# Spreading token rows by 32-row groups of TensorE, and moving the spreads, a permutation and the gelu in the order of work

### Which function is being tuned?

```
def peer(h, w_q, keys, u, v):
    q = (hb @ w_q).reshape(PEER_BLOCK, PEER_HEADS, 2, PEER_DQ // 2)
    s = jnp.einsum('thid,ikd->thik', q, keys)
    s1, i1 = lax.top_k(s[:, :, 0], PEER_TOPK)
    s2, i2 = lax.top_k(s[:, :, 1], PEER_TOPK)
    cand = s1[..., :, None] + s2[..., None, :]
    sc, ci = lax.top_k(cand, PEER_TOPK)
    e = i1[ci // 16] * N_KEYS + i2[ci % 16]
    g = jax.nn.softmax(sc, axis=-1)
    act = jax.nn.gelu(jnp.einsum('thkd,td->thk', u[e], hb)) * g
    return jnp.einsum('thk,thkd->td', act, v[e])
```

### Which lines change?

The four tokens of a spread lie in one group of 32 partitions. A spread now reads only these 32 rows of the token tile and of the identity, and spreads of different groups, two or four of them, are issued in turns. The four first spreads stand ahead of the three later outputs instead of behind the scores of the third query chunk. The first permutation stands between the two halves of the third query chunk. On ScalarE, the copies of later queries come behind the gelu of their batch instead of ahead of it.

```diff
@@ front_order
     yield "PS", 1
+    yield "SPREAD", (0, 1, 2, 3)
     for h, t in OUT_LATER:
         yield "OUT", (h, t)
+    yield "PERM", 0
     yield "PQ0", 2
     yield "PS", 2
-    yield "PERM", 0
-    for u in range(4):
-        yield "SPREAD", u
     yield "PQ0", 3
@@ expert_order
             yield "DOTS", t, b
-            for u in range(len(quads)):
-                if first[u] // BATCH == b + 1:
-                    yield "SPREAD", t, u
+            us = tuple(u for u in range(len(quads)) if first[u] // BATCH == b + 1)
+            if us:
+                yield "SPREAD", t, us
             for _ in range(QUERIES[b] if t == 0 and b < len(QUERIES) else 0):
                 yield "PQ", None, QUERY_ORDER[m]
                 m += 1
-            for u in range(2) if b == NB - 1 and t < T - 1 else ():
-                yield "SPREAD", t + 1, u
+            if b == NB - 1 and t < T - 1:
+                yield "SPREAD", t + 1, (0, 1)
             yield "SUM", t, b
-            for u in range(2, 4) if b == NB - 1 and t < T - 1 else ():
-                yield "SPREAD", t + 1, u
+            if b == NB - 1 and t < T - 1:
+                yield "SPREAD", t + 1, (2, 3)
...
+def gelu_first():
+    held = []
+    for step, t, i in expert_order():
+        if step == "PQ":
+            held.append((step, t, i))
+            continue
+        yield step, t, i
+        if step == "SUM":
+            yield from held
+            held = []
+    assert not held
@@ ScalarE
             take_scores(0, 1)
+            take_spread(0, (0, 1, 2, 3))
             for i in range(3):
                 take_out(i)
...
             deviation(1)
-            take_spread(0, 0)
             act.wait_ge(S["x_added"], 6)
             deviation(2)
-            for u in range(1, 4):
-                take_spread(0, u)
             take_queries(3)
             take_scores(0, 3)
             norm2_act_take(K, act, (1, 2))
-            for step, t, i in expert_order():
+            for step, t, i in gelu_first():
@@ TensorE
-            def spread_out(t, u):
-                r, a = spreads(t)[0][u]
-                tok = 32 * a + 4 * r
+            def spread_out(t, us):
+                quads = [spreads(t)[0][u] for u in us]
+                assert len({a for _, a in quads}) == len(us)
                 for c in range(2):
-                    name = ("spread", t, u, c)
-                    K.wait_bank(pe, name)
+                    for u in us:
+                        K.wait_bank(pe, ("spread", t, u, c))
                     for g in range(4):
-                        mm = nc.tensor.matmul(K.bank(name)[32 * g:32 * g + 32, :], K.ident[:, tok + g:tok + g + 1].to_broadcast([P, 32]),
-                                              K.h2(t)[:, c * 512:(c + 1) * 512], start=True, stop=True)
-                    K.full(mm)
+                        for u, (r, a) in zip(us, quads):
+                            rows, tok = slice(32 * a, 32 * a + 32), 32 * a + 4 * r + g
+                            mm = nc.tensor.matmul(K.bank(("spread", t, u, c))[32 * g:32 * g + 32, :],
+                                                  K.ident[rows, tok:tok + 1].to_broadcast([32, 32]),
+                                                  K.h2(t)[rows, c * 512:(c + 1) * 512], start=True, stop=True)
+                            if g == 3:
+                                K.full(mm)
...
             scores(0, 1)
+            spread_out(0, (0, 1, 2, 3))
             for h, t in OUT_LATER:
                 out(h, t)
             K.wait_weights(pe, ("big", W_PQ + 2))
+            K.wait_bank(pe, ("perm", 0, 0))
             K.wait_bank(pe, ("pq0", 2))
-            queries(2, (0, 1, 2, 3))
+            queries(2, (0, 1))
+            permute(0, 0, False)
+            queries(2, (2, 3))
             K.wait_taken(pe, ("pq0", 2))
             scores(0, 2)
-            permute(0, 0)
-            for u in range(4):
-                spread_out(0, u)
```

More of the change, by code:

```diff
@@ L293, in plan @@
             for c in range(2):
-                G.add(("spread", 0, i, c), "act")
+                for u in i:
+                    G.add(("spread", 0, u, c), "act")
     acc = [G.held[b] for b in ACC]
@@ L304, in plan @@
             for c in range(2):
-                G.add(("spread", t, i, c), "act")
+                for u in i:
+                    G.add(("spread", t, u, c), "act")
         if step == "SCORES":
@@ L1993, in soft, with take_spread @@
                 nc.scalar.activation(some, some, ACT.Exp).then_inc(S["soft_exp"], 1)
[L1995 to L2003, removed]
-                for c in range(2):
-                    name = ("spread", t, u, c)
-                    K.wait_full(act, name)
-                    K.took(nc.scalar.copy(spread_h[:, SPREAD_PLACES[place], c * 512:(c + 1) * 512], K.bank(name)[:, :]), name)
+            def take_spread(t, us):
+                before = sum(len(spreads(x)[0]) for x in range(t))
+                for c in range(2):
+                    for u in us:
+                        if c == 0 and before + u == 0:
+                            act.wait_ge(S["h_ready"], T + 1)
+                        if c == 0 and before + u == 4:
+                            act.wait_ge(S["h_ready"], 2 * T)
+                        place, old = spread_places()[before + u]
+                        if c == 0 and old:
+                            act.wait_ge(S["dot_done"], old)
+                        name = ("spread", t, u, c)
+                        K.wait_full(act, name)
+                        K.took(nc.scalar.copy(spread_h[:, SPREAD_PLACES[place], c * 512:(c + 1) * 512], K.bank(name)[:, :]), name)
             act.wait_ge(S["x_added"], 2)
@@ L2082, in out, with permute @@
                 K.full(mm)
-            def permute(t, i):
+            def permute(t, i, ready=True):
                 name = ("perm", t, i)
-                K.wait_bank(pe, name)
+                if ready:
+                    K.wait_bank(pe, name)
                 pe.wait_ge(S["perm_in"], 1 + PARTS.index((t, i)))
```

### Where does the old version spend its time?

One profiled execution on the slowest core, in us unless ns is written; L12 is line 12 of the kernel. 1 busy time (PEld: TensorE's weight loads), 2 busy tenths in 40 slices (PEclk: granted clock), 3 DMA queues, 4 the chain that ended last, 5 costly groups with the idle time before them and its releaser, 6 DMA issues. The chain is left out here.

```text
span 3565.4 us, 41638 instructions
## 1 busy us (share of the span) xinstructions
PE 2740.5 (77%) x15518; PEld 1284.6 (36%) x15518; DVE 2081.4 (58%) x4857; ACT 849.5 (24%) x1940; POOL 978.7 (27%) x868
## 2 busy tenths in 40 slices
PE   7999889999766555565589998999997666556554
PEld 4555656564312111111155456555652121111110
DVE  4975641156696676555469566311576967865554
ACT  1126630022322111111111266300223221111111
POOL 0000410014544454444300005000144444444442
PEclk8999999999988777867689999999999886777777
DMA  5231542339999999999942315323499999999997
GB/s 219 104 111 63 189 157 112 146 147 388 395 418 417 421 418 417 421 418 417 399 172 98 116 67 200 157 94 132 191 409 398 417 420 421 421 415 421 421 418 306
DMA packets 135068, 1022.30 MB, mean 287 GB/s; under 512 B 15297, under 2 KB 17025, under 8 KB 25293
## 3 DMA queue, kind: packets, MB, share of 16 engines
q0 software_dynamic: 110592, 805.36, 54.8%
q1 hardware_dynamic: 20400, 201.50, 14.9%
q10 hardware_dynamic: 3872, 12.78, 1.1%
HBM read 1015.48 MB, written 4.10 MB: 286 GB/s over the span
## 5 line engine op out<-in xcount | busy, mean ns | idle before, releaser
L2370 DVE CUSTOM_DVE_ANT_0 arena<-arena 128x1024 f32<-128x1024 f32 x768 | 924.8, 1224 | 512.5 <-DMA arena<-in_experts_dram,arena 509.4
L1964 POOL DMA_INDIRECT arena<-in_experts_dram,arena x768 | 872.3, 1136 | 1242.5 <-PE bank L2178 895.7
L2178 PE MATMUL bank<-arena 128*32 128x512 f32 x3072 | 586.2, 903 | 713.6 <-DVE arena L2382 713.6
L2007 ACT COPY arena<-bank 128x512 f32<-128x512 f32 x544 | 317.7, 587 | 929.0 <-PE bank L2103 858.3
L2178 PEld LDWEIGHTS bank<-arena 128*32 128x32 f32 x3072 | 103.1, 140 | 1084.6 <-DVE arena L2382 864.7
L2103 PE MATMUL bank<-hn,consts 128*32 128x512 f32 x2240 | 331.3, 721 | 0.0
L883 DVE SCALAR_TENSOR_TENSOR arena<-arena,vec 128x399 f32<-128x399 f32 (+1 forms) x576 | 315.3, 622 | 0.0
L987 PE MATMUL bank<-hT,arena 128*128 128x384 f32 x896 | 294.8, 492 | 10.0 <-PEq L646 10.0
L1669 PE MATMUL bank<-hT,arena 128*128 128x384 f32 x768 | 255.7, 487 | 0.0
L2103 PE MATMUL bank<-arena,consts 128*32 128x512 f32 x2112 | 250.3, 614 | 2.1 <-DVE arena L2323 2.1
L987 PEld LDWEIGHTS bank<-hT,arena 128*128 128x128 f32 x896 | 172.3, 193 | 130.3 <-issue 14.7
(11 more groups left out here) (273 smaller groups left out, 2975.5 us busy)
## 6 DMA issues: line engine op xcount, KB each, us to landing
arena<-in_w_big_dram SPq DMA_DIRECT2D x84, 2048.0 KB, 8.8
arena<-sums_scratch ACTq DMA_DIRECT2D x24, 512.0 KB, 4.7
arena<-in_experts_dram,arena POOLq DMA_INDIRECT x768, 15.1
arena<-mod_scratch SPq DMA_DIRECT2D x8, 1024.0 KB, 12.2
arena<-in_w_uq_dram SPq DMA_DIRECT2D x6, 768.0 KB, 4.9
arena<-in_w_ukv_dram SPq DMA_DIRECT2D x2, 1024.0 KB, 4.8
arena<-in_h0T_dram SPq DMA_DIRECT2D x2, 1024.0 KB, 5.6
out_new_state_dram<-arena SPq DMA_DIRECT2D x8, 256.0 KB, 3.5
```

The costliest lines, as they stand in the source:

```text
L1964: nc.gpsimd.indirect_dma_start(row(k), None, io["experts"], bass.IndirectOffsetOnAxis(ap=ei[:, t % 2, column(t, n):column(t, n) + 1], axis ...
L2007: K.took(nc.scalar.copy(spread_h[:, SPREAD_PLACES[place], c * 512:(c + 1) * 512], K.bank(name)[:, :]), name)
L2178: mm = nc.tensor.matmul(K.ps[ACC[c]][32 * a:32 * a + 32, :], Z[:, j % 2, a, 28 - 4 * r:60 - 4 * r], rw[:, D + c * 512:D + (c + 1) * 512], ...
L2370: nc.vector.tensor_tensor_reduce(out=U_rows, in0=U_rows, in1=spread_h[:, SPREAD_PLACES[spread_places()[n_use][0]], :], scale=1.0, scalar=0 ...
```

### How long did it take before?

| what | before |
|---|---|
| median of three runs | 3566.01 us (3560.93 to 3566.21) |
| span of the profiled execution | 3565.4 us |
| busy TensorE / VectorE / ScalarE / GpSimd | 77% / 58% / 24% / 27% of the span |
| indirect gathers | 768, 805.36 MB, 54.8% of the 16 transfer engines' span |
| all spreads on TensorE (L2103) | 331.3 us in 2240 records and 250.3 us in 2112 |
| spread copies on ScalarE (L2007) | 544, 317.7 us, mean 587 ns |
| mean granted TensorE clock | 0.880 |

### What did the forecast say?

Each layer was taken as bound by its transfers from the first expert row on. 6 us ahead of that row, 5 from the holes and 1 from later spreads made 12 us: 3554 us, 8 times in 10 between 3545 and 3564.

### Faster or slower?

New time over old: 0.9932, so faster.

The changed kernel takes 3542.26 us (median of five runs, 3535.32 to 3544.54), the kernel before 3566.21 us (median of five, 3560.93 to 3569.57). The ratio is 0.9932, 95% interval 0.9921 to 0.9943, so the change saves about 24 us, 20 to 28. The execution that was profiled took 3535.32 us (span 3533.0), the fastest of the five.

What follows compares the result with a forecast made beforehand.

Steps and rivals of the forecast that it cites:

- The earlier first gather: Ahead of each layer's first expert row: the permutation comes at about 772.5 instead of 775.60 us, 3 us earlier per layer.
- the loss in the stretch behind the first gather: Behind each layer's first rows: holes where no buffer is free cost 1.8 and 4.6 us; 5 us expected to go.
- two short holes behind the first batch: At 804 to 808 us layer 1 loses 1.8 us, at 2572 to 2580 layer 2 loses 4.6; most should go.
- another microsecond or two: Later spreads shorten a busy TensorE and may close this much more; counted as 1 us in the sum.
- The gelu behind the copies: Behind layer 2's first batch: VectorE waited 10.50 us for gelu, which stands behind spread copies and a query copy.
- The other spreads inside the saturated part should change nothing: Where transfers already run full, the remaining spreads in the new form should neither gain nor lose time.
- The way to a slower end: Ahead of the outputs: spreads cost 7 us, permutation 2 us later per layer; 3570 us if holes stay. Slower overall: 0.07.

### Why was the prediction right about the front and wrong about the size?

The prediction was 12 us of gain, 3554 us, range 3545 to 3564; the kernel became 24 us faster, 3542.26 us, below the range. The direction and the places were right, the size of one term was not.

- **The earlier first gather: right.** Forecast were 3 us for each layer, from spreads of 2 to 2.5 us ahead of the outputs and a permutation behind half of the third query chunk. Measured are 2.9 and 3.4 us, and the four first spreads took 2.42 us. It takes both parts: with the new order and spreads over all 128 rows, the first gather came 1.5 to 4.3 us later than before in the two kernels that have this form (39.8 to 42.3 us after the start of the routing, against 38), since four such spreads took 7.07 us.
- **The step that failed: the loss in the stretch behind the first gather was put at about 6 us for both layers, and the change took 24.5 us out of it** (12.7 and 11.8 us from the first gather to the layer's last addition, the gather stretch, by the traces). The mechanism, row buffers that come free late behind the gelu, was right; the term was sized too small. The prediction read the loss off the idle share of the transfers in two short holes behind the first batch (1.8 and 4.6 us), expected 5 us of them to go, and gave the later stretches "another microsecond or two", since it held each layer to be bound by its transfers from the first row on. But of the six 20 us stretches behind the hole in layer 1 four moved 383 to 405 GB/s and the last 349, where a full one moves 420. Against 420 GB/s, 140 us of layer 1 lacked 11.5 us of transfer before and 0.7 us after. Only 3.4 of these 11.5 us lie in the 20 us of the hole that the prediction looked at; the other 8 show in the stretches behind it. The rates of the 40 slices of the span, about 89 us each, had shown it before the change: the first two full slices of each layer (10 and 11, 30 and 31) moved 388 and 395, and 409 and 398 GB/s, the next eight 415 to 421.
- **The main cause of the measured outcome: TensorE made the sums that free a batch's row buffers too late, and the gathers starved.** In the kernel before, TensorE was busy 16.5 to 18.9 of every 20 us for the 140 us that begin 20 us behind the first gather of layer 1, while the later queries were computed. For each batch it made spreads (3.62 us) and one or two queries, then stood 0.78 us or more for gelu and gates, the gelu standing behind a query copy on ScalarE, and only then made the sum. With the change the second sum of layer 1 came 27.4 us after the first gather instead of 37.3, and the thirteenth 150.0 instead of 161.0; in the same stretch the transfers rose to 418 to 423 GB/s with one exception (401). The gather stretches became 12.7 and 11.8 us shorter, and the loop starts 3 us earlier in each layer. This gives 24.5 and 6.2 us by one pair of traces, and 24 us in the timed medians; code that no part of the change touches varied by 13.5 us between traces.
- **No one part is the cause.** Gelu first alone won 10.3 and 9.5 us of the gather stretch, the 32-row spreads alone 4.1 and 5.7, the earlier place of the first spreads and the permutation alone 4.2 and 4.7. Their sum is 18.6 and 19.9 us, more than the 12.7 and 11.8 of all three: they shorten the same loop of spreads, queries and sum, and with all three the transfers are nearly full and nothing is left to win there. So two of them look dispensable from the other side: without gelu first the kernel took 3543.44 us, hardly more than with it; and with 128-row spreads the gather stretch kept its whole gain, while the kernel took 3550.22 us because the first gather came later. With spreads and permutation at their old places it took 3552.91 us, and the gather stretches were 3.2 and 3.7 us longer than with the whole change.
- **The gelu behind the copies was named rightly.** VectorE's first wait for it in layer 2 went from 10.50 to 2.20 us. That the wait returned (2.5 to 6.9 us on VectorE in nine of the next eleven batches of layer 1, 0.78 us or more on TensorE ahead of each sum) was not read from the trace.
- **"The other spreads inside the saturated part should change nothing": held.** From 1000 to 1700 us the transfers moved 418 GB/s before and 419 after.
- **The way to a slower end, row groups that run one after the other (3570 us), did not come about:** four spreads went from 7.09 to 2.42 us, 2.9 times faster, and two from 3.62 to 1.95 us, 1.86 times. The Trainium skill, "TensorE: Matmul & The Clock Gate", section "Why this matters for your kernels", gives 3.07 times for four tiles of 32 rows with 512 columns; the 2.9 times here agree roughly.

What stays open: how the gain divides. Gelu first or the 32-row spreads can be left out of the changed kernel without a loss of more than 3.1 us in the gather stretch of either layer, so no single share can be given. Nor is it shown how much of the gain the first two batches make alone: in layer 1, by the sums 9.9 of the 11.0 us were won there, by the rates only 3.4 of the 11.5 us of lost transfer lie in the first hole. With the earlier first spreads and permutation alone the second sum came 3.5 us earlier, the later sums kept their spacing, and the gather stretch of that layer won 4.2 us; no kernel moved the second sum by the whole 9.9 us and left the later ones as they were.

### What carries over to other kernels?

Measure a transfer-bound stretch in GB/s against its best stretch, not by the busy share of the transfer engines: 0.98 or 0.99 busy hid a loss of 7 to 9%. Where buffers are recycled, look at every batch of the loop, the first ones above all, for the last engine to release them, and expect several small cures of one loop to overlap: test them singly and together before keeping all. And an early start that is bought by moving work ahead of it pays only if the moved work is short; here the same move lost 1.5 to 4.3 us or won 2.9 to 3.4, depending on the form of the spread.

### What did the runs show of the hardware?

The faster spreads lowered the granted TensorE clock. In every execution of the four kernels with 32-row spreads the mean was 0.79 to 0.81, in those of the four with 128-row spreads 0.88 to 0.89. In the saturated part, one 700 us stretch of the kernel before and then of the changed one (columns as above):

```profile
1000.00:1700.00 700.00, 411.50 (x2668) 103.16 (x2672) 459.37 (x1123) 123.99 (x254) 312.70 (x276) 0.78 1.01 418
```

```profile
1000.00:1700.00 700.00, 428.65 (x2628) 85.24 (x2632) 451.71 (x1095) 117.65 (x250) 316.43 (x278) 0.63 1.01 419
```

The profile page's row of the spreads of the second and third token tile says the same. In the changed kernel they run in groups of 32 rows side by side, and they took as long in all; first before and then after (line, engine, operation, shapes, count, busy us, mean ns of one, idle before):

```profile
L2103 PE MATMUL bank<-hn,consts 128*32 128x512 f32 x2240 | 331.3, 721 | 0.0
```

```profile
L2123 PE MATMUL bank<-hn,consts 32*32 32x512 f32 x2240 | 331.3, 763 | 0.0
```

TensorE is busy longer with narrower spreads, with more of its time at the lower of its two levels, 1.2 GHz (mean 0.63 against 0.78). The sums, which the change left as they are, took 648.7 us in all instead of 586.2, while the spreads of the first token tile, most of which run ahead of this stretch, fell from 250.3 to 152.3 us. This costs nothing in the saturated part, since the transfers set the pace. In the query stretch the fall can be seen close by, in the changed kernel:

```profile
812.00:816.00 4.00, 4.00 (x39) 2.80 (x16) 0.92 (x3) 2.05 (x4) 3.08 (x4) 1.00 1.03 434
816.00:820.00 4.00, 0.56 (x3) 0.15 (x1) 1.14 (x2) 0.00 (x0) 0.19 (x1) 0.83 0.99 418
820.00:824.00 4.00, 0.81 (x4) 0.20 (x8) 2.27 (x8) 0.47 (x2) 0.00 (x0) 0.50 1.02 424
```

TensorE had run out of work and was waiting for rows (0.56 us busy of 4); the clock fell to 0.50, the lower level, and the next two queries took 9.80 us where 7.17 are usual. A part of what the narrower spreads save in this stretch is thus given back. Of use it would have been little: the transfers were full up to 830.88 us (423 GB/s), and in the 20 us behind, the one exception of 401 GB/s, they lacked 0.9 us against 420.

The other thing not expected: code that all the kernels share, everything outside the marked stretches, took from 1473.3 to 1486.8 us in eight profiled executions, 13.5 us of spread in code that holds no part of the change. Differences of a few microseconds between two profiled executions should therefore be read between marks inside the trace.
